# Attaching TensorE's semaphore increments only where another engine waits, in a four-layer hybrid decoder step

## What was changed

A matmul no longer adds to the semaphore when it is issued. It gets only a running number. When an operation of another engine needs a matmul with number seq, `_pe_resolve` looks for the earliest increment already attached to a matmul numbered seq or later; if there is none, it attaches one to the last matmul issued so far, whichever that is, and the wait is for that.

```diff
+        self.PEL = Buf("PE_LAZY")
+        self.pe_seq = 0
+        self.pe_last = None
+        self.pe_incs = []
+
+    def _pe_resolve(self, seq):
...
+        best = None
+        for sq, cnt in self.pe_incs[::-1]:
+            if sq >= seq:
+                best = cnt
+            else:
+                break
+        if best is not None:
+            return best
+        self.ecnt['p'] += 1
+        self.pe_last.then_inc(self.esem['p'], 1)
+        self.pe_incs.append((self.pe_seq, self.ecnt['p']))
+        return self.ecnt['p']
 
     def _wait(self, e, tok):
         sem, val = tok
+        if sem is self.PEL:
+            if e == 'p':
+                return
+            sem, val = self.esem['p'], self._pe_resolve(val)
         if e == 'p' and sem is self.esem['p']:
             return
...
     def op(self, e, fn, r=(), w=()):
         self._deps(e, r, w)
         inst = fn(self.eng[e])
+        if e == 'p':
+            self.pe_seq += 1
+            self.pe_last = inst
+            self._upd((self.PEL, self.pe_seq), r, w)
+            return
         self.ecnt[e] += 1
         inst.then_inc(self.esem[e], 1)
         self._upd((self.esem[e], self.ecnt[e]), r, w)
...
     def barrier(self):
-        toks = [(self.esem[e], self.ecnt[e]) for e in self.eng if self.ecnt[e] > 0] + list(self.alltoks.values())
+        toks = [(self.esem[e], self.ecnt[e]) for e in self.eng if self.ecnt[e] > 0 and e != 'p'] + list(self.alltoks.values())
+        if self.pe_seq > 0:
+            toks.append((self.PEL, self.pe_seq))
```

More of the change, by code:

```diff
@@ L44, in __init__ @@
         self.alltoks = {}
+        self.PEL = Buf("PE_LAZY")
[3 more added lines that the diff above has]
+    def _pe_resolve(self, seq):
+        for sq, cnt in reversed(self.pe_incs):
+            if sq < seq:
+                break
+            best = cnt
+        else:
+            best = None
+        best = None
+        for sq, cnt in self.pe_incs[::-1]:
+            if sq >= seq:
+                best = cnt
+            else:
+                break
+        if best is not None:
[4 more added lines that the diff above has]
+        return self.ecnt['p']
     def _wait(self, e, tok):
         sem, val = tok
+        if sem is self.PEL:
+            if e == 'p':
+                return
+            sem, val = self.esem['p'], self._pe_resolve(val)
         if e == 'p' and sem is self.esem['p']:
```

## The computation

```python
def even_mixer(x, pos, conv_buf, s0, win_k, win_v, w_in, ...):
    qkv_a, gate_a, a_in, b_in, q_b, k_b, v_b, gate_b = jnp.split(x @ w_in, EVEN_SPLITS, axis=-1)
    qkv_a, new_conv = causal_conv(qkv_a, conv_buf, conv_w)
    ...
    o_a, new_s = gated_delta_rule(q_a, k_a, v_a, log_decay, beta, s0)      # chunkwise, a triangular inverse per chunk
    o_b = swa_prompt(q_b, k_b, v_b, sinks)                                  # or swa_sample
    y = jnp.concatenate([o_a, o_b], axis=-1) @ w_out                        # each branch gated first
...
def odd_mixer(x, s0, lb, w_in, norm_g, w_out):
    q, f, i, gate = jnp.split(x @ w_in, 4, axis=-1)
    ...
    o, new_s = hgrn2_recurrence(q, k, v, logf, s0)
    return (rms_norm(o, norm_g).reshape(n, l, D_MODEL) * jax.nn.silu(gate)) @ w_out, new_s
...
def post_layer(x, y, p, g, b, w_ple_proj, w_ple_gate):
    h = layer_norm(DEEPNORM_ALPHA * x + y, g, b)
    return h + jax.nn.sigmoid(h @ w_ple_gate) * (p @ w_ple_proj)
```

## The kernel as it stood

| what | value |
|---|---|
| median of 2 runs | 16648.6 us (16638.13 to 16659.06) |
| the profiled execution, its own time | 16673.0 us |
| its span (slowest core) | 16671.6 us |
| spans of the 8 cores | 16618.8 to 16671.6 us |
| mean granted TensorE clock of a core | 0.678 to 0.681 |
| busy: PE, PEld, DVE, ACT | 52%, 34%, 42%, 24% |
| chain that ended last: PE, DVE, ACT, issue, DMA | 43%, 27%, 13%, 11%, 4% |

### Profiler output for the unedited kernel

The page is one execution under the profiler, slowest core; times in us unless marked ns, Lnnn a source line. Parts: engine busy times, 40 slices in busy tenths (PEclk is TensorE's granted clock), DMA queues, the critical chain, the costliest instruction groups (busy, mean ns, idle before and its releaser), DMA issues.

```text
span 16671.6 us, 160203 instructions; the slowest of 8 cores (16618.8 to 16671.6 us)
## 1 busy us (share of the span) xinstructions
PE 8721.9 (52%) x55784; PEld 5706.5 (34%) x55784; DVE 7003.2 (42%) x10841; ACT 4016.2 (24%) x7033; POOL 0.2 (0%) x4
## 2 busy tenths in 40 slices
PE   3555555555543555555535555555555535555555
PEld 2434434343331322233223434334443312223322
DVE  3444444444333444444434444444443334444444
ACT  1222222222212222222222222222221222222222
POOL 0000000000000000000000000000000000000000
PEclk8677667666766666666666667666666666666676
DMA  2000000000002000000120000000000020000001
GB/s 67 11 9 9 11 9 11 9 9 11 17 27 71 13 15 15 12 15 13 46 65 9 11 9 9 11 9 10 10 9 15 23 80 15 12 14 15 15 13 46
DMA packets 232716, 333.98 MB, mean 20 GB/s; under 512 B 40482, under 2 KB 171682, under 8 KB 231924
## 3 DMA queue, kind: packets, MB, share of 16 engines
q1 hardware_dynamic: 231924, 323.73, 6.1%
HBM read 226.56 MB, written 101.03 MB: 20 GB/s over the span
## 4 chain that ended last, share of the span: by engine, by line
PE 43%; DVE 27%; ACT 13%; issue 11%; DMA 4%; DVEq 1%; SPq 1%; ACTq 0%
PE PA L313 5%; PE PA L332 5%; PE PA L768 4%; PE PT L279 3%; PE PA L469 3%; PE PA L449 2%; PE PA L561 2%; DVE SfC_L L852 2%; PE PA L562 2%; ACT pr_L L695 2%; PE PA L567 2%; ACT SbC_L L856 2%; PE PA L843 1%; PE PA L782 1%; DVE xT L281 1%
## 5 line engine op out<-in xcount | busy, mean ns | idle before, releaser
L768 PE MATMUL PA<-win_L,xT 128*128 128x512 bf16 x4608 | 1124.8, 407 | 0.0
L313 PE MATMUL PA<-wout,xT 128*128 128x512 bf16 x2304 | 823.2, 535 | 145.9 <-DVE xT L281 145.9
L332 PE MATMUL PA<-wgate,xT 128*128 128x512 bf16 x2304 | 790.6, 518 | 129.4 <-DVE xT L281 70.9
L279 PE MATMUL PT<-ident_b,ocb 128*128 128x128 bf16 x1152 | 145.6, 306 | 1238.8 <-DVE ocb L874 826.1
L279 PE MATMUL PT<-ident_b,pb 128*128 128x128 bf16 x288 | 53.5, 288 | 1237.9 <-ACT pb L302 1204.4
L561 PE MATMUL PA<-big_L 128*128 128x128 f32 x2304 | 629.5, 367 | 110.9 <-DVE big_L L557 110.9
L768 PEld LDWEIGHTS PA<-win_L,xT 128*128 128x128 bf16 x4608 | 476.7, 105 | 605.3 <-issue 263.9
L567 PE MATMUL PA<-Pm_L,big_L 128*128 128x128 f32 x2304 | 402.5, 329 | 535.2 <-ACT big_L L565 535.2
L843 PE MATMUL PA<-SbC_L,qTo_L 128*32 128x128 bf16 x2304 | 292.5, 307 | 659.9 <-ACT SbC_L L856 557.2
L279 PE MATMUL PT<-ident_b,xb 128*128 128x128 bf16 x2304 | 237.4, 265 | 730.4 <-ACT xb L299 312.1
L562 PE MATMUL PA<-big_L 128*128 128x128 f32 x2304 | 585.5, 347 | 0.0
(11 more groups left out here) (261 smaller groups left out, 19057.9 us busy)
## 6 DMA issues: line engine op xcount, KB each, us to landing
hP<-xin SPq DMA_DIRECT2D x96, 512.0 KB
xin<-hP SPq DMA_DIRECT2D x96, 512.0 KB
xin<-w_in_odd SPq DMA_DIRECT2D x64, 512.0 KB
xin<-w_in_even SPq DMA_DIRECT2D x48, 512.0 KB
xin<-w_pgate SPq DMA_DIRECT2D x32, 512.0 KB
xin<-xp SPq DMA_DIRECT2D x32, 512.0 KB
pin<-pp SPq DMA_DIRECT2D x128, 128.0 KB
SfC_L<-hg_s SPq DMA_DIRECT2D x32, 512.0 KB, 4.3
```

What stands on the lines that cost most here:

```text
L279: PE(lambda e: e.transpose(PT[:, i, :], src_fn(i), ident_b[:]), r=rbufs + [Bidb], w=[BPT])
L313: PE(lambda e: e.matmul(pb(1 + n), oT[:, kc, :], wout[:, kc, n * 512:(n + 1) * 512], start=(kc == 0), stop=(kc == 7)), r=[BoT, Bwout], w=[ ...
L332: PE(lambda e: e.matmul(pb(3 + n), hnT[:, kc, :], wgate[:, kc, n * 512:(n + 1) * 512], start=(kc == 0), stop=(kc == 7)), r=[BhnT, Bwgate], ...
L768: PE(lambda e: e.matmul(pb(b0 + n), xT[:, kc, :], win[:, kc, c0 + n * 512:c0 + (n + 1) * 512], start=(kc == 0), stop=(kc == 7)), r=[Bwin, ...
```

## Expected

The prediction took the kernel as bound by a chain passing between engines. Longer waits of 180 us (odd tiles) and 250 us (even), less some 60 us saved, gave +370 us: 17020 us, range 16800 to 17240.

## Measured

Run time went up by 2.7%.

The changed kernel took 17081.45 us (median of 11 runs, 16972.98 to 17177.44) against 16648.85 us (median of 10): 1.0268 of before, 95% interval 1.023 to 1.0306. It is slower, by about as much as forecast. The program has a slower state, in which the cores of one die run at a lower clock: all ratios are of executions outside it, and where one die of a profiled execution was in it, only cores of the other die are read.

The account below looks back on a forecast made before the run.

Parts of the forecast that it names:

- The streams have nothing to give: All matmul streams: they cannot get shorter; sixteen matmuls of 512 columns already take about 217 ns each, 512 columns at 2.4 GHz.
- an increment costs TensorE no visible time: Matmuls on TensorE: they already run at column speed with an increment on every one, so dropping increments saves no visible time.
- the sign: Whole kernel, direction of the change: slower by over 2% had chance 0.57, within 2% 0.38, faster by over 2% 0.05.
- A wait ends at the last matmul issued when it is written: All waits on TensorE: each ends at the last matmul issued when the wait was written, not at the one needed.
- The first projection of an odd tile: Odd tile: the first ACT on a projection now waits for all sixteen matmuls, about 0.6 us more on the chain.
- The gate, the same again: Odd tile, at the gate: the same over-long wait as at the first projection, again about 0.6 us.
- The recurrence, 0.43 us in three of four steps: Odd tile: DVE needs four of eight matmuls but will wait for all, 0.43 us in three steps of four.
- the masked scores: Odd tile, ahead of the recurrence's steps: the same 0.43 us wait once more; all odd-tile losses about 2.5 us a tile.
- L687, at most 3.42 us, taken as 2.7: Even tile, second attention group: scaling waits for sixteen inverse instructions it does not need; at most 3.42 us, taken as 2.7.
- smaller even cases: Even tiles, other over-long waits, not named singly: 0.8 us a tile.
- 60 us saved by waits that a later half no longer needs: Later halves of split steps: a second wait is no longer needed, saving about 0.07 us each, some 60 us in all.
- the thirty a tile: Strongest way to the other side: about thirty saved waits a tile on the chain return 300 us, ending near 16720 us.

## Afterwards

### Why the prediction was right

The change made the kernel 2.68% slower (interval 2.3% to 3.06%; 16648.85 to 17081.45 us). The main cause is that waits of the other engines ended at later matmuls than the ones whose results they read. With every matmul incrementing as before but the waits moved, the kernel took 1.0255 of before; with about 42,200 fewer semaphore updates on each core but the waits exact, it took 1.0019, which cannot be told from no change. The largest single case is the scaling of the second attention group's scores (L687), which came to wait for sixteen matmul instructions of the triangular inverse whose result it does not read: DVE's idle time ahead of it rose from 32 to 222 us, and moving this one wait alone made the kernel 1.41% slower (interval 0.66% to 2.16%; by the times within its tiles 2.21 us in each of 72, or 159 us). With the waits moved in the odd layers alone it was 1.09% slower (0.61% to 1.57%).

The executions differ in granted clock, and a core's span falls by 12.7 us for each 0.001 of it (20 executions of the kernel before). Put at like clocks by that line, an estimate, the change costs 428 us, the waits moved with all increments kept 428, exact waits with fewer increments -5, L687 alone 154 and the odd layers alone 189.

Point by point:

- *The streams have nothing to give; an increment costs TensorE no visible time.* Right. Sixteen matmuls of 512 columns took 3.62 us with one increment as with sixteen. The Trainium skill has a rule that could have turned the sign: by "TensorE: Matmul & The Clock Gate", the section on the cost of the per-tile semaphore tail, increments of matmuls on array tiles serialize at 26.3 ns each. No such tail shows in transposes that follow each other on the whole array: from the start of the last of eight to DVE's start behind them it was 417 ns with eight increments and with one.
- *A wait ends at the last matmul issued when it is written.* Right, and it is the whole effect, as the runs with all increments and with fewer show.
- *The first projection of an odd tile: its consumer waits for all sixteen matmuls, 0.6 us.* Right: VectorE's step behind it came 46 us later in 72 tiles, 0.63 us each.
- *The gate, the same again.* The term is right, though the total hides it: from the last projection matmul to the gate's multiply it was 1.27 us before and 1.90 us after. In the profiled execution the projection stream ran more often at 2.4 GHz (its matmuls averaged 384 ns, 407 before) and covered the difference. With the waits moved in the odd layers alone the hand-over was 1.90 us too, behind a stream that ended 0.3 us later than in the changed kernel.
- *The recurrence, 0.43 us in three of four steps, and the masked scores.* Right: idle time of 0.48 us a step became 0.90 us, and the masked scores came 31 us later in all. The odd layers were to take 180 us more. From the end of their first tile to that of the last they took 162 us more in the changed kernel's profile, at a higher granted clock than before (0.685 against 0.679), and 196 us more with the waits moved in them alone (0.678).
- *L687, at most 3.42 us, taken as 2.7, and 0.8 us for smaller even cases.* Right: L687 came 3.2 us later in its tile, of which 0.5 us is the delay of the inverse's first addition ahead of it, which waited for the attention's product, and 2.67 us (192 us in 72 tiles) its own. The first addition and the delta state's correction (L599) lost 66 us, 0.9 us a tile. The even layers took 201 us more in the profiles where 250 us were forecast, since part of the delay is given back: the sixteen matmul instructions of the inverse's third level, which ran mostly at 1.2 GHz in 64% of the even tiles before, did so in 33% after.
- *60 us saved by waits that a later half no longer needs.* The size of one was right, 0.17 us became 0.10 us, but not the number: the gap shrank at 353 places of VectorE, all in the recurrence and behind it, some five in an odd tile and none in an even one. That is 24 us. So the thirty a tile that could have brought the time back to 16720 us did not exist either.
- *The sum.* 370 us were forecast and the medians grew by 433 us. That the spans of the profiled executions grew by just 371.5 us is luck: the one of the changed kernel had the higher clock (0.684 to 0.686 against 0.678 to 0.681). What is short of 428 us at like clocks is mostly the saving that was put too high.

What stays open: the smaller even cases were not moved alone. And why the delay moves the clock of the inverse's third level was not followed. Together with a slower execution it hid what a repair of L687 gives back: with one increment more, on the last score, the changed kernel lost the wait (222 to 27 us) but took 1.0266 of before (interval 1.0167 to 1.0364). In it that stream ran mostly at 1.2 GHz in 97% of the even tiles, and the whole execution at a lower granted clock (0.666 to 0.678). Its even layers did take 64 us less than the changed kernel's, its odd layers, with the same instructions, 82 us more; at like clocks the repair returned about 144 us, an estimate from three executions.

### What to carry to other kernels

An increment that no one waits for cost no time that these runs could tell (about 42,200 on each core: 1.0019, interval 0.9975 to 1.0062), but a wait that names a later producer does: where two streams are interleaved on one queue, "the last one issued" can belong to the other stream. If increments are to be saved, find out first which instructions the waits name and put them there; here that halved the semaphore updates and left the time as it was. Before a wait is moved, read from the timeline what else stands in that queue between the needed instruction and the new one, and what the waiting engine does meanwhile. Where executions differ in granted clock, compare them at like clocks, or by the layers that an edit leaves alone: a repair worth some 144 us was invisible in the ratio.

### What the runs showed of the hardware

- The hand-over from TensorE to VectorE behind eight transposes took 417 ns from the last start, in the median, with eight increments or one.
- A second wait ahead of a VectorE instruction, for matmuls that had already finished, cost about 0.07 us: the gap between two halves was 0.17 us with it and 0.10 us without.
- A delay in one place moved the granted clock of a stream that follows some microseconds later. The inverse's third-level stream took 2.75 us before (2.85 us with the waits moved in the odd layers alone), 2.37 us with L687 held back by 3.2 us in the changed kernel (2.34 us with all increments kept), and 3.14 us with L687 held back by only 0.5 us. So the time at the end of a tile is not that of the wait alone: with that wait moved by itself, 3.21 us were lost at L687 and 2.21 us at the inverse's last addition.
- The granted clock of one kernel differs between executions: cores of the kernel before had means of 0.666 to 0.694, and 12.7 us of some 16650 went with each 0.001.
